# Twelve more weight slots per layer as Strassen pairs, with the weight sums made by DMAs

### What does this kernel compute?

```python
for l in range(DEPTH_2):                       # 2 layers
    h = rms_norm(x, pre_norm_g[l])
    proj = h @ w_in[l]
    (a_val, a_glu, a_gate, b_q, b_f, b_i, b_gate,
     c_xbc, c_dt, c_z, d_cq, d_ckv, d_kr, d_gate) = jnp.split(proj, split_at, axis=-1)
    y_a = conformer_conv_branch(a_val, a_glu, a_gate, ...)
    y_b = hgrn2_branch(b_q, b_f, b_i, b_gate, ...)
    y_c = ssd_branch(c_xbc, c_dt, c_z, ...)
    y_d = mla_branch(d_cq, d_ckv, d_kr, d_gate, positions, ...)   # latent attention
    y = jnp.concatenate([y_a, y_b, y_c, y_d], axis=-1) @ w_out[l]
    x = x + rms_norm(y, post_norm_g[l])
```

### Which lines change?

Slots 10 to 21 become six more Strassen pairs (`MIXED`): 42 products per layer, one or two in each of the 24 places that held a half slot. The sums of weight blocks of all 11 pairs of a layer, old and new, are no longer made by VectorE: GpSimd's DMA queue builds them in a DRAM buffer `wsum` ahead of the second block (copies of blocks, then DMAs with `accum_op=ALU.add`, in four rounds with a wait for all transfers after each of the first three), and the ring loads them as further slots, so that a pair has four loads (3.5 slots) instead of two. The load queue waits for all sums before the first of these. The activation sums move to the layer's start, with one sign turned. `LATE_DST`, the places where gates and products are kept, and the order of the layer's end are rearranged: the last pair's gate is taken in two halves, its third product group and the output's products come in another order.

```diff
+MIXED = (10, 12, 14, 16, 18, 20)
 LATE = (22, 24, 26)
...
+PAIRS = MIXED + LATE + (NPROJ, NPROJ + 2)
+PRODUCTS = (0, 1, 2, 3, 5, 4, 6)
+USE = {j: PRODUCTS for j in PAIRS}
+USE[NPROJ] = (0, 3, 4, 5, 2, 1, 6)
+MIXES = [(j, x) for j in MIXED for x in PRODUCTS]
+MIX_PLACES = [2, 2, 1, 2, 2, 2, 2, 1, 2, 2, 2, 1] * 2
...
                 for k, (j, y) in enumerate(LOADS):
+                    if l == 0 and (j, y) == (PAIRS[0], 1):
+                        sp.wait_ge(SEMS["w_sums"], 16 * NSUMS)
+                    load(LAYER0 + NLOADS * l + k, load_source(l, j, y))
...
-                def half(i):
-
-                    part(10 + i // 2, 4 * (i % 2), 4 * (i % 2) + 4)
+                def mix(p):
+
+                    for j, x in MIX_PLACES[p]:
+                        late(j, x)
...
                     for x in products:
                         b = late_bank(l, j, x)
-                        if x == 0:
-                            slot(r0)
-                        if x == 2:
-                            slot(r1)
-                            pe.wait_ge(*n("sa_ready", 2 if j == 22 else 1))
-                        if x == 5:
+                        y, z = place_of(j, x)
+                        if z == 0:
+                            slot(ring_at(l, j, y))
+                        if (j, x) == (PAIRS[0], 2):
                             pe.wait_ge(*n("sa_ready"))
                         take(b)
                         for k in range(4):
-                            ins = mm(bank(b)[:, 0:256], left[x][:, k * P:k * P + P], right[x][:, k, :],
+                            ins = mm(bank(b)[:, 0:256], pair_block(l, j, x)[:, k * P:k * P + P], right[x][:, k, :],
                                      start=(k == 0), stop=(k == 3))
...
                     d_score(h, 2)
-                    half(6 * h)
+                    mix(6 * h)
...
+            pool.wait_ge(SEMS["ffg"], 1)
+            pairs = [(l, j) for l in range(LAYERS) for j in PAIRS]
...
+            for l, j in pairs:
+                a11, a12, a21, a22 = weight_blocks(l, j)
+                for x, src in ((3, a21), (2, a11), (5, a21), (4, a12)):
+                    sum_step(l, j, x, src)
+                if place_of(j, 1) != (0, 1):
+                    sum_step(l, j, 0, a11)
+                    sum_step(l, j, 1, a12)
+            pool.wait_ge(SEMS["w_sums"], 16 * sums[0])
+            for l, j in pairs:
+                a11, a12, a21, a22 = weight_blocks(l, j)
+                sum_step(l, j, 3, a22, accum_op=ALU.add)
+                sum_step(l, j, 5, a11, accum_op=ALU.add)
+            pool.wait_ge(SEMS["w_sums"], 16 * sums[0])
+            for l, j in pairs:
+                sum_step(l, j, 2, sum_block(l, j, 3), accum_op=ALU.add)
+            pool.wait_ge(SEMS["w_sums"], 16 * sums[0])
+            for l, j in pairs:
+                sum_step(l, j, 4, sum_block(l, j, 2), accum_op=ALU.add)
...
+                def mix_added(j):
+                    late_add(j, 0)
+                    join()
+                    late_add(j, 1)
+                    join()
...
+                for x in range(4):
+                    side_sum(x)
                 gated(0)
...
                 weighed(0, 3)
+                mix_added(10)
                 b_prep()
...
-                side_sum(0)
+                mix_added(16)
...
-                weight_sum(22, 0)
+                mix_added(20)
                 xs(3)
-                weight_sum(22, 1)
...
                 join()
                 out_side(0)
-                out_weight(0, 0)
                 late_add(26, 0)
-                out_weight(0, 1)
                 c_end()
+                a_end(HF[1])
                 late_add(26, 1)
-                a_end()
                 join()
+                out_side(2)
                 out_side(1)
-                out_side(2)
+                a_end(HF[0])
+                join()
                 out_side(3)
-                out_weight(1, 0)
-                out_weight(1, 1)
```

More of the change, by code:

```diff
@@ L115, with place_of, layer_loads @@
 PLACES = [GATES[sum(PLACES[:p]):sum(PLACES[:p + 1])] for p in range(len(PLACES))]
+MIXED = (10, 12, 14, 16, 18, 20)
 LATE = (22, 24, 26)
-LATE_DST = {22: 26, 24: 24, 26: 22}
-LATE_ORDER = (0, 1, 2, 3, 5, 4, 6)
-OUT_ORDER = [(0, 0), (0, 3), (1, 0), (0, 1), (0, 2), (0, 4), (0, 5), (0, 6), (1, 3), (1, 1), (1, 2), (1, 4), (1, 5), (1, 6)]
+LATE_DST = {10: 2, 12: 4, 14: 10, 16: 12, 18: 14, 20: 20, 22: 26, 24: 24, 26: 22}
+PAIRS = MIXED + LATE + (NPROJ, NPROJ + 2)
[4 more added lines that the diff above has]
+MIX_PLACES = [2, 2, 1, 2, 2, 2, 2, 1, 2, 2, 2, 1] * 2
+MIX_PLACES = [MIXES[sum(MIX_PLACES[:p]):sum(MIX_PLACES[:p + 1])] for p in range(len(MIX_PLACES))]
+NADDED = len(MIXED) + 8
+OUT_ORDER = [(g, x) for g in range(2) for x in USE[NPROJ + 2 * g]]
+def place_of(j, x):
+    return divmod(USE[j].index(x), 2)
+def layer_loads():
+    loads = []
+    for j in range(NPROJ + KD):
+        if j in PAIRS:
+            loads += [(j, y) for y in range(4)]
+        elif j - 1 not in PAIRS:
+            loads.append((j, 0))
+    return loads
+LOADS = layer_loads()
+NLOADS = len(LOADS)
+LOAD_AT = {key: k for k, key in enumerate(LOADS)}
+NSUMS = LAYERS * (8 * len(PAIRS) + 2)
 def in_bank(l, j):
@@ L387, in build, with ring_at, weight_blocks, sum_block @@
         SIDE = X[:].rearrange("p a b -> p (a b)")[:, 0:4096].rearrange("p (x a b) -> p x a b", x=4, a=4)
-        LATE_W = {22: (PJ2[:, 22, :], PJ2[:, 23, :], PJ2[:, 19, :]), 24: (CA[:, 0, :], CA[:, 1, :], PJ2[:, 16, :]),
-                  26: (PJ2[:, 19, :], R[:, 0:SEQ], POSF[:, :])}
         LATE_GT = {j: GT[0 if j == 24 else 1] for j in LATE}
+        LATE_GT |= {j: PJ2[:, 22 - 2 * (y % 2):24 - 2 * (y % 2), :] for y, j in enumerate(MIXED)}
+        LATE_GT[20] = PJ2[:, 16:20:3, :]
+        GATE_GT = {20: GT[0], 22: GT[1], 24: GT[0], 26: GT[0]}
         OSIDE = SC[:, 0:4096].rearrange("p (x a b) -> p x a b", x=4, a=4)
         YLO, YHI = PJ2[:, 24:28, :], PJ2[:, 20:24, :]
-        OUT_W = [(PJ2[:, 12, :], PJ2[:, 13, :], PJ2[:, 16, :]), (PJ2[:, 14, :], PJ2[:, 15, :], PJ2[:, 17, :])]
         OUT_Z = [PJ2[:, 8:10, :], PJ2[:, 10:12, :]]
         LAYER0 = a["wst"].shape[0] - LAYERS * (NPROJ + KD)
+        def ring_at(l, j, y=0):
+            return (LAYER0 + NLOADS * l + LOAD_AT[j, y]) % WSLOTS
+        def weight_blocks(l, j):
+            w0, w1 = (a["wst"][LAYER0 + (NPROJ + KD) * l + j + x] for x in range(2))
+            return w0[:, 0:512], w0[:, 512:1024], w1[:, 0:512], w1[:, 512:1024]
+        def sum_block(l, j, x):
+            y, z = place_of(j, x)
+            return a["wsum"][l, PAIRS.index(j), y, :, 512 * z:512 * z + 512]
+        def load_source(l, j, y):
+            slot_ = a["wst"][LAYER0 + (NPROJ + KD) * l + j]
+            if j not in PAIRS or USE[j][2 * y:2 * y + 2] == (0, 1):
+                return slot_
+            if y == 3:
+                return weight_blocks(l, j)[3]
+            return a["wsum"][l, PAIRS.index(j), y]
+        def pair_block(l, j, x):
+            y, z = place_of(j, x)
+            return ring[:, ring_at(l, j, y), 512 * z:512 * z + 512]
         def bank(b):
@@ L424, in _, with load @@
             w = a["wst"]
-            def load(k):
+            def load(k, src=None):
                 if k >= WSLOTS:
                     sp.wait_ge(*n(f"w_free{k % WSLOTS}"))
-                sp.dma_start(ring[:, k % WSLOTS, :], w[k]).then_inc(SEMS[f"w_ready{k % WSLOTS}"], 16)
+                src = w[k] if src is None else src
+                sp.dma_start(ring[:, k % WSLOTS, 0:src.shape[1]], src).then_inc(SEMS[f"w_ready{k % WSLOTS}"], 16)
             n.base["w_free3"] = 1
@@ L451, in _ @@
             for l in range(LAYERS):
-                for j in range(NPROJ + KD):
-                    load(LAYER0 + (NPROJ + KD) * l + j)
-                    if j == 4:
+                for k, (j, y) in enumerate(LOADS):
+                    if l == 0 and (j, y) == (PAIRS[0], 1):
+                        sp.wait_ge(SEMS["w_sums"], 16 * NSUMS)
+                    load(LAYER0 + NLOADS * l + k, load_source(l, j, y))
+                    if (j, y) == (4, 0):
                         sp.wait_ge(SEMS["x1_ready"], 10)
@@ L989, in late @@
                         for k in range(4):
-                            ins = mm(bank(b)[:, 0:256], left[x][:, k * P:k * P + P], right[x][:, k, :],
+                            ins = mm(bank(b)[:, 0:256], pair_block(l, j, x)[:, k * P:k * P + P], right[x][:, k, :],
                                      start=(k == 0), stop=(k == 3))
[L992 to L995, removed]
+                            if k == 0 and z == 0:
+                                freed(ins, (ring_at(l, j, y) - 1) % WSLOTS)
                         ins.then_inc(SEMS[f"ba{b}"], 1)
@@ L1225, in head @@
                 def head(l, j, h, lo=0, hi=KD, first=False):
+                    r = ring_at(l, j)
                     if lo == 0:
                         if h == 0:
-                            slot(j)
```

(72 more changed lines are left out.)

143 lines of the change are left out of this document (53 added, 90 removed).

### What does the profiler show before the change?

One profiled execution on the slowest core, in us unless ns is written; L12 is line 12 of the kernel. 1 busy time (PEld: TensorE's weight loads), 2 busy tenths in 40 slices (PEclk: granted clock), 3 DMA queues, 4 the chain that ended last, 5 costly groups with the idle time before them and its releaser, 6 DMA issues.

```text
span 1481.8 us, 19050 instructions
## 1 busy us (share of the span) xinstructions
PE 1459.8 (99%) x7324; PEld 1106.2 (75%) x7324; DVE 963.4 (65%) x1709; ACT 456.2 (31%) x950; POOL 43.6 (3%) x40
## 2 busy tenths in 40 slices
PE   9999999999999999999999999999999999999997
PEld 6886777888888888888888854555878845556875
DVE  6849477623778666777634257778784476877864
ACT  3674544430121111111100142233543342243442
POOL 0252000000000000000000000000000000000000
PEclk9999999999999999999999999999999999999999
DMA  5211111142113222222222232112132312111132
GB/s 218 86 43 58 57 58 58 58 162 86 71 58 115 85 86 86 85 86 86 85 86 95 73 118 71 43 58 72 44 127 87 115 57 71 43 58 43 58 123 77
DMA packets 38297, 120.10 MB, mean 81 GB/s; under 512 B 4000, under 2 KB 8352, under 8 KB 37696
## 3 DMA queue, kind: packets, MB, share of 16 engines
q1 hardware_dynamic: 37872, 116.66, 22.5%
q0 software_dynamic: 336, 2.23, 0.4%
HBM read 112.58 MB, written 6.29 MB: 80 GB/s over the span
## 4 chain that ended last, share of the span: by engine, by line
PE 91%; DVE 6%; DVEq 1%; issue 1%; ACT 1%; DMA 0%; SPq 0%; ACTq 0%
PE PS L865 21%; PE PS L962 16%; PE PS L932 9%; PE PS L685 5%; PE PS L536 5%; PE PS L1234 4%; PE PS L809 4%; PE PS L1411 3%; PE PS L990 3%; PE PS L1387 3%; PE PS L525 2%; PE PS L641 2%; PE PS L1033 1%; PE PS L1081 1%; PE PS L1049 1%; PE PS L779 1%
## 5 line engine op out<-in xcount | busy, mean ns | idle before, releaser
L962 PE MATMUL PS<-HN,ring 128*128 128x512 f32 x576 | 258.0, 595 | 0.0
L962 PEld LDWEIGHTS PS<-HN,ring 128*128 128x128 f32 x576 | 107.1, 190 | 120.9 <-issue 118.6
L865 PE MATMUL PS<-SC 128*128 128x257 f32 x624 | 144.0, 380 | 1.7 <-DVEq L2221 1.6
L1746 ACT ACTIVATE SC<-PS 128x257 f32<-128x257 f32 x60 | 23.1, 384 | 371.4 <-PE PS L865 292.3
L865 PEld LDWEIGHTS PS<-SC 128*128 128x128 f32 x624 | 118.2, 190 | 19.5 <-DVEq L2221 2.5
L2857 DVE SCALAR_TENSOR_TENSOR SC<-SC 128x512 f32<-128x512 f32 x120 | 90.1, 751 | 6.0 <-DVE SC L2840 1.0
L865 PE MATMUL PS<-HN,ring 128*128 128x257 f32 x352 | 79.8, 380 | 0.0
L865 PEld LDWEIGHTS PS<-HN,ring 128*128 128x128 f32 x352 | 66.8, 190 | 9.5
L536 PE MATMUL PS<-HN,ring 128*128 128x257 f32 (+1 forms) x320 | 71.6, 383 | 0.0
L536 PEld LDWEIGHTS PS<-HN,ring 128*128 128x128 f32 x320 | 60.4, 190 | 10.1 <-issue 1.0
L1234 PE MATMUL PS<-HN,ring 128*128 128x256 f32 x256 | 56.4, 380 | 0.0
(11 more groups left out here) (582 smaller groups left out, 2657.0 us busy)
## 6 DMA issues: line engine op xcount, KB each, us to landing
ring<-wst SPq DMA_DIRECT2D x188, 512.0 KB, 3.3
outT<-X SPq DMA_DIRECT2D x18, 256.0 KB, 4.4
X<-xT SPq DMA_DIRECT2D x16, 264.0 KB, 5.7
X<-outT SPq DMA_DIRECT2D x16, 256.0 KB, 5.0
V<-small POOLq DMA_DIRECT2D x2, 1024.0 KB, 7.1
outT<-X SPq DMA_DIRECT2D x4, 384.0 KB, 2.6
V<-s5w SPq DMA_DIRECT2D x1, 1280.0 KB, 10.5
consts<-cst SPq DMA_DIRECT2D x1, 1236.0 KB, 13.1
```

Of the source, the lines that this page charges most:

```text
L865: ins = mm(PS[at % 8 // 2][:, at % 2, 0:257], left[:, b * P:b * P + P], right[:, b, :], start=(b == 0), stop=(b == 3))
L962: ins = mm(bank(b), ring[:, r, i * P:i * P + P], HN[:, i, 0:SEQ], start=(i == 0), stop=(i == KD - 1))
```

### What were the times without the change?

| | |
|---|---|
| time, median of three runs (lowest, highest) | 1483.83 us (1483.76, 1484.14) |
| time of the profiled execution | 1483.91 us |
| span of the profiled execution | 1481.8 us |
| TensorE busy, share of the span | 1459.8 us, 99% |
| VectorE busy | 963.4 us, 65% |
| ScalarE busy | 456.2 us, 31% |
| GpSimd busy | 43.6 us, 3% |
| moved by DMA | 120.10 MB, mean 81 GB/s |
| a weight load of 512 KB, issue to landing | 3.3 us (median of 188) |
| a VectorE addition of 512 columns (L2530, 37 of them) | 694 ns mean |

### What was predicted before the run?

TensorE was taken to set the time where the change acts: 19.4 us saved in attention and some 2 at the layers' ends, against 2 to 3 us of new waits, gave 1465 us, 1457 to 1478 in 8 of 10 cases.

### What happened to the run time?

Change in run time: +0.5%.

| | before | after |
|---|---|---|
| median, us (lowest to highest) | 1483.99 (1483.76 to 1484.36, 4 runs) | 1492.98 (1488.64 to 1493.47, 4 runs) |
| profiled execution, us | 1483.91 | 1493.19 |
| its span, us | 1481.8 | 1491.4 |

The ratio is 1.005, with a 95% interval of 1.0039 to 1.0062: slower by about 9 us, where 19 us less was forecast. The page of the changed kernel: span, TensorE and VectorE, DMA in 40 slices (tenths, GB/s), the two DMA queues with packets, MB and share of 16 engines, the transfers with KB and median time to landing.

The account below looks back on a forecast made before the run.

Parts of the forecast that it names:

- TensorE's saved work: Attention, both layers: 24 half slots, about 82.4 us, become 42 products, 72.7 us; saves 9.7 us a layer, 19.4 in all.
- The layer's end: TensorE's waits for the last pair's gate, 3.1 + 1.8 us; halved gates and no VectorE weight sums give back some 2 us.
- I expect them to be done in time, without starving the ring: Weight-sum DMAs, 47 MB from about 445 to 905 us: some 100 GB/s more, finished in time and not starving ring loads.
- In time: The weight sums' 180 transfers end before the first summed load, at about 905 us.
- the feared way to a slower kernel: Adding DMAs far below plain loads' rate: sums end some 60 us late, TensorE stands at the first pair, about 1525 us.
- Slower: Whole kernel: the outcome of a slower time than before, chance 0.14, against 0.81 for faster by over 0.2%.
- The waits in attention: Attention: VectorE's added load puts 2 to 3 us of new waits on TensorE.
- VectorE's additions: Six sets of additions a layer, each 3.5 ops of 512 columns at 0.69 us, some 15 us on VectorE.
- nearly 90%: VectorE's estimated load in attention after the change, from which 2 to 3 us of new waits were taken.

### Why was the prediction wrong?

The forecast was 1465 us and the measured time 1493. Of these 28 us, some 15 were lost in the feed-forward part, which runs ahead of the changed slots, some 14 in attention, and the layers' ends gave 1.4 us more than was counted on.

- **TensorE's saved work was right.** The count was 24 half slots against 42 products, 9.7 us saved per layer. In a variant that ran layer 0's attention at the full clock (no sums' transfers, no additions, one product moved), TensorE's busy time there was 113.10 us against 122.55 before, 9.45 us less. The layer's end was forecast at some 2 us and gave 3.4 us: the output products' stretch is 25.56 and 25.29 us instead of 27.12 and 27.13, since TensorE's waits there fell from 4.9 to 2.0 us over both layers.
- **The main cause of the slower kernel is the DMA that builds the weight sums.** The step that failed was "I expect them to be done in time, without starving the ring". It spread 47 MB over 460 us, some 100 GB/s. Nothing in the kernel spreads it: GpSimd put the first 92 transfers into its queue within 48 us, the DMA engines were at a mean share of 0.92 in the feed-forward part, and from 448 to 545 us a ring load took 10.7 us to land in place of 3.7, so that TensorE stood in front of its new slots. That stretch became 14.9 us longer: 10.1 us of recorded waits, about 3.2 us in which the matmuls after the two longest waits ran at a reduced clock (5.25 and 5.39 us, not 3.71), and small change. With the transfers left out the kernel took 1477.4 us instead of 1493.0, and that stretch was back at its old length. TensorE waited for the loads themselves: VectorE, which needs them too, waited 15.1 us for ring loads from 430 to 695 us, where its list of waits before has no such entry, and the two engines started again within 0.01 us of each other.
- **"In time" was right.** The last transfer was done by some 720 us, almost 200 us before the first summed load; the feared way to a slower kernel, late sums and a stand at the first pair, did not happen. Slower had been given a chance of 0.14, for a reason that did not occur. It was the haste that cost. With the same transfers paced by the landing of the ring's loads the feed-forward stretch lost next to nothing, and a part of the price came back later (4.5 us) where they piled up again; that kernel took 1487.4 us.
- **The waits in attention were sized at 2 to 3 us, and 16.5 us were lost there.** This is the second step that failed. Of the 19.4 us saved on TensorE only 2.9 us came out; the rest went into 12.8 us of new waits and 3 to 4 us of reduced clock. The size of VectorE's additions was about right (15 us counted per layer, 12.2 measured). The argument took VectorE's load of the whole stretch, estimated at nearly 90% (97.94 us of work would be 86% of the forecast length), and put a few us of waits on it. But the kernel before had waits of only 1.2 us over both stretches, and some steps had hardly any slack, which a mean load does not show.
- **Two things made these waits.** First, the additions: those of the first new pair stand ahead of the work that a step of the second branch needs, which had 0.9 us of slack; they take 3.1 us and cost 2.2 us of waiting in each layer. With the additions left out the attention stretches fell to 118.85 us, 6.1 us of the 16.5. Second, the cover: the matmuls between two attention steps are what hides VectorE's and ScalarE's work between them. Six of the 24 places between two steps hold one product, 1.73 us instead of 3.49. In a kernel without the sums' transfers and without the additions, attention took 120.5 and 122.2 us with 8.8 us of waits; with its lone products computed twice, so that every place was as long as before, 123.9 us with 1.5 us of waits, over both layers each time. The 20.8 us of doubled products cost only 9.0 us of time (1472.5 to 1481.5 us). So a good part of what the pairs save in attention was time that TensorE, in this order of steps, would have to wait anyway.
- **A wait costs more than its length.** Behind waits the granted clock often fell for a few us, and this was in no term of the sum: behind the two longest in the feed-forward part (2.61 and 2.83 us) the next matmuls took 1.5 and 1.7 us longer. It varies between executions: with the transfers left out, the attention stretches of the traced execution ran at a granted clock of 0.96, in the changed kernel at 0.99.
- **What stays open.** How much of the remaining waits other orders of products and additions would remove was not tried beyond moving one product, which moved the wait to the next step; neither was a pacing that keeps the adding transfers apart, nor full places together with the additions. The transfers cost 15.6 us with the additions there and 10.7 us without them (1483.2 to 1472.5 us); this difference is not explained.

### What carries over to other kernels?

Background DMA is not free because it fits the mean bandwidth: look at what its queue can issue at once, and at the slack of the loads beside it in us of landing time, and hold the transfers back by a semaphore that advances with the loads (here this won back 5.6 of the 15.6 us that they cost). Where matmuls fill the gaps of a dependent chain, removing some of them pays only down to the chain's own length; a stretch without waits before the change may have none because it is balanced, so follow each chain (which engine, from which step to which, how much slack) and don't take the mean load of an engine. When a removal falls short, double the work in the place in question: if the time grows by clearly less than the added work, the place was covering a wait.

### What was not expected of the hardware?

- The granted clock fell during or after waits as short as 2.0 us, and cost up to 1.7 us each time: 8 matmuls of 257 columns took 5.39 us instead of 3.71, at a mean grant of 0.72 from 524 to 530 us. It did not fall after every such wait: behind the wait of 2.09 us at 1002.77 us in the trace after, the next rows run at their old length (1.14 us for 64 records), while behind 2.01 us in the kernel without sums and additions the same row took 1.91 us. Two shorter waits in a row, of 0.62 and 1.08 us, were enough in layer 1 of the kernel with one product moved: the two products behind them (1270.19 us) took 5.36 us, at a mean grant of 0.66 from 1270 to 1275 us; in layer 0 the same two waits, 0.63 and 1.09 us, cost nothing.
- Executions differ with it. With waits in attention, the kernel without sums and additions took 1470.42, 1471.5, 1473.59 and 1476.67 us in four runs, at mean granted clocks of 0.997, 0.996, 0.995 and 0.993; with the places filled up, ten runs lay between 1481.18 and 1481.93 us, at 0.998 to 0.999.
- The DMA share tells little about bytes: plain copies beside the loads moved 328 GB/s at a share of 0.97 (448 to 500 us), the stretch with adding transfers 203 GB/s at 0.98 (545 to 640 us). The second delayed the loads less (8.2 us to landing, against 10.7 from 448 to 545 us).
